# VectorE takes four kinds of TensorE's products out of PSUM one gather slot later

### What does this kernel compute?

```python
proj = x @ w_in                    # ua, va, q, k, v, r, gk_low, g_a, g_b
y_a = gelu(ua) * z                 # z: causal 128x128 spatial gate over LN(gelu(va)), plus b_s
y_b = silu(r) * o_norm             # o: gated linear attention with a recurrent state
m  = sigmoid(g_a) * (y_a @ w_br_a) + sigmoid(g_b) * (y_b @ w_br_b)
x1 = LN(alpha * x + m @ w_o)
# per token: 8 heads x 16 experts, product keys, top 16
h  = gelu(einsum('thkd,td->thk', u_tab[idx], x1))
x2 = LN(alpha * x1 + einsum('thk,thkd->td', gate * h, v_tab[idx]))
x3 = x2 + (p @ w_pe) * sigmoid(x2 @ w_pg)
```

### What does the change do?

Group 1's `ot`, `brb`, `z` and `bra` get a `take` entry one slot after their `job`, as `wo` has it. That entry stands behind the next slot's dot in VectorE's order. The count by which others know that VectorE is done (`DVE_DONE`) is made from VectorE's new order, where it came from the order of the jobs.

```diff
+TAKEN = ("wo", "ot", "brb", "z", "bra")
...
     takes = {}
     for (n, k), events in behind.items():
         for e in events:
-            if e[:3] == ("job", 1, "wo"):
+            if e[0] == "job" and e[1] == 1 and e[2] in TAKEN:
                 takes.setdefault(divmod(TOPK * n + k + 1, TOPK), []).append(("take", e))
     for at, events in takes.items():
         behind[at] = events + behind.get(at, [])
...
-DVE_DONE = {e: n + 1 for n, e in enumerate(e for e in JOB if e[2] in ON_DVE and not late(e))}
+FIRST_ROWS = [(0, "wo", i, 0) for i in range(4)]
+
+
+def on_arrival(e):
+
+    if e[0] != "job" or e[2] not in ON_DVE or late(e) or e[2] in ("row", "pe"):
+        return False
+    return e[1:] in FIRST_ROWS if e[2] == "wo" else not (e[1] == 1 and e[2] in TAKEN)
+
+
+def dve_jobs():
+
+    for e in PLAN:
+        if on_arrival(e):
+            yield e
+        elif e[0] == "take":
+            yield e[1]
+        elif e[0] == "sample dot":
+            yield from (("job", 1, "row", e[1], half) for half in range(2))
+
+
+DVE_DONE = {e: n + 1 for n, e in enumerate(dve_jobs())}
...
                 if what == "job":
-                    if e in DVE_DONE and e[2] not in ("row", "pe") and e[2] != "wo" or e[1:] in FIRST_ROWS:
+                    if on_arrival(e):
                         combine(e)
```

More of the change, by code:

```diff
@@ L336 @@
 ACT_DONE = {e: n + 1 for n, e in enumerate(e for e in JOB if e[2] not in ON_DVE or late(e))}
-DVE_DONE = {e: n + 1 for n, e in enumerate(e for e in JOB if e[2] in ON_DVE and not late(e))}
+FIRST_ROWS = [(0, "wo", i, 0) for i in range(4)]
[12 more added lines that the diff above has]
+DVE_DONE = {e: n + 1 for n, e in enumerate(dve_jobs())}
+assert len(DVE_DONE) == sum(e[2] in ON_DVE and not late(e) for e in JOB)
 JOB_AT = list(JOB)
-FIRST_ROWS = [(0, "wo", i, 0) for i in range(4)]
 BANKS = 3
```

### What did one profiled run look like?

One profiled execution on the slowest core, in us unless ns is written; L12 is line 12 of the kernel. 1 busy time (PEld: TensorE's weight loads), 2 busy tenths in 40 slices (PEclk: granted clock), 3 DMA queues, 4 the chain that ended last, 5 costly groups with the idle time before them and its releaser, 6 DMA issues.

```text
span 2013.1 us, 21007 instructions
## 1 busy us (share of the span) xinstructions
PE 1606.3 (80%) x7338; PEld 948.8 (47%) x7338; DVE 1160.9 (58%) x3034; ACT 426.2 (21%) x861; POOL 1003.5 (50%) x1069
## 2 busy tenths in 40 slices
PE   9999998999878789998968886575655666586577
PEld 7888887755644455665625541141311111131124
DVE  1110247776777556856676666666876667575422
ACT  2311211224322221421112130121211111211012
POOL 0000006455556456554655666666566666666553
PEclk9999999999978898999988999887887888898889
DMA  7336529899999999999998999989999999999885
GB/s 289 119 138 232 187 85 352 323 411 364 353 383 412 396 350 410 412 409 354 388 363 301 409 385 409 408 317 359 332 371 368 347 352 353 361 361 386 335 301 171
DMA packets 173190, 672.22 MB, mean 334 GB/s; under 512 B 20727, under 2 KB 24439, under 8 KB 159262
## 3 DMA queue, kind: packets, MB, share of 16 engines
q0 software_dynamic: 151520, 546.94, 71.2%
q1 hardware_dynamic: 21494, 123.88, 15.9%
q10 hardware_dynamic: 72, 0.07, 0.0%
HBM read 663.40 MB, written 7.41 MB: 333 GB/s over the span
## 4 chain that ended last, share of the span: by engine, by line
PE 47%; DVE 22%; issue 12%; another core or an unknown queue 8%; DMA 4%; POOL 4%; ACT 1%; SPq 0%; DVEq 0%; PEld 0%; PEldq 0%; POOLq 0%
PE PJ L1761 17%; DVE at L1495 10%; PE PJ L1634 9%; PE PJ L1618 7%; PE Y L1809 5%; DMA at<-in_u_tab,idx 2%; POOL at L786 2%; PE PJ L1645 2%; POOL at L768 2%; DVE at L1362 1%; DMA at<-in_v_tab,idxV 1%; PE PJ L1657 1%; DVE inds L1361 1%; DVE inds L1364 1%
## 5 line engine op out<-in xcount | busy, mean ns | idle before, releaser
L768 POOL DMA_INDIRECT at<-in_u_tab,idx x512 | 487.1, 951 | 605.4 <-DVEq L1380 297.6
L1495 DVE CUSTOM_DVE_ANT_0 at<-at,XD 128x1024 f32<-128x1024 f32 x512 | 610.8, 1215 | 129.1 <-DMA at<-in_u_tab,idx 89.9
L786 POOL DMA_INDIRECT at<-in_v_tab,idxV x512 | 485.6, 948 | 359.3 <-PE Y L1809 139.6
L1809 PE MATMUL Y<-at,at 128*32 128x512 f32 x1920 | 483.1, 672 | 124.2 <-DMA at<-in_v_tab,idxV 73.9
L1761 PE MATMUL PJ<-at,at 128*128 128x264 f32 (+2 forms) x1920 | 417.5, 377 | 13.3 <-issue 5.8
L1761 PEld LDWEIGHTS PJ<-at,at 128*128 128x128 f32 x1920 | 348.6, 194 | 87.5 <-issue 24.9
L1809 PEld LDWEIGHTS Y<-at,at 128*32 128x32 f32 x1920 | 103.3, 118 | 441.3 <-issue 271.5
L1634 PE MATMUL PJ<-at,at 128*128 128x256 f32 (+2 forms) x960 | 230.3, 396 | 15.5 <-issue 12.8
L1634 PEld LDWEIGHTS PJ<-at,at 128*128 128x128 f32 (+2 forms) x960 | 170.3, 181 | 72.9 <-issue 30.4
L1618 PE MATMUL PJ<-at,at 128*128 128x256 f32 (+1 forms) x640 | 147.3, 388 | 4.8 <-issue 4.7
L1618 PEld LDWEIGHTS PJ<-at,at 128*128 128x128 f32 (+1 forms) x640 | 110.2, 174 | 41.7 <-issue 13.9
(11 more groups left out here) (280 smaller groups left out, 1424.9 us busy)
## 6 DMA issues: line engine op xcount, KB each, us to landing
at<-in_w_blk SPq DMA_DIRECT2D x72, 1024.0 KB
at<-in_w_q SPq DMA_DIRECT2D x16, 1024.0 KB, 6.8
at<-in_w_o SPq DMA_DIRECT2D x8, 1024.0 KB, 6.9
at<-in_u_tab,idx POOLq DMA_INDIRECT x512
at<-in_v_tab,idxV POOLq DMA_INDIRECT x512
at<-in_state SPq DMA_DIRECT2D x4, 1024.0 KB, 8.7
out_st_s<-at SPq DMA_DIRECT2D x4, 1024.0 KB
at<-in_w_pg SPq DMA_DIRECT2D x2, 2048.0 KB
```

The source lines that it names most:

```text
L768: pool.indirect_dma_start(ubuf[slot], None, u_tab, bass.IndirectOffsetOnAxis(rows_of, 0)).then_inc(u_in[slot], 16)
L786: pool.indirect_dma_start(vbuf[slot], None, v_tab, bass.IndirectOffsetOnAxis(rows_of, 0)).then_inc(v_in[slot], 16)
L1495: v.tensor_tensor_reduce(out=t, in0=t, in1=XD[:, :], scale=1.0, scalar=0.0, op0=ALU.mult, op1=ALU.add, accum_out=hraw[:, n % 2, k:k + 1]). ...
L1809: last = mm(Y[32 * c:32 * c + 32, s, :], wpadV[d // PAIR % 2][:, g, :], vbuf[slot][:, 512 * s:512 * s + 512], start=False, stop=final)
```

### What were the times without the change?

| | |
|---|---|
| time, median of 3 (range) | 1857.79 us (1855.26 to 1862.65) |
| span of the profiled execution | 2013.1 us |
| PE, DVE, POOL, ACT busy | 80%, 58%, 50%, 21% of the span |
| one dot on VectorE (L1495, 512 of them) | 1.215 us |
| gathers of u and v (L768, L786, 512 each) | 951 and 948 ns of GpSimd each |
| DMA over the span | 334 GB/s |
| mean granted TensorE clock | 0.900 |

### What was expected?

The DMA queues were taken to bound the stage, along with three engines tied by program order. 10 us gained where DMA's rate falls, minus 2 us of later products, gave 8 us net: 1850 us, 8 times in 10 between 1829 and 1863.

### What happened to the run time?

About level: a run takes 0.29% more time than it did.

The kernel takes 1863.25 us after the change (17 runs, 1859.20 to 1864.72) against 1857.79 us before (17 runs, 1854.63 to 1862.65): a ratio of 1.0029, 95% interval 1.0022 to 1.0037. It is slower by some 5.5 us.

A forecast was written before the change was run, and what follows sets the result against it.

The forecast's parts named there:

- DMA bounds the stage, and most of VectorE's waiting is covered: At brb's products DMA moves 395 and 412 GB/s; VectorE's long waits there are mostly covered by gathers already queued.
- 10 us to be won where DMA's rate falls: Stretches 500 to 550, 750 to 800, 900 to 950 us: some 10 of 15 us lacking counted as gain.
- The 15 us of slack: Lacking against 412 GB/s: 7.3 us at 500 to 550 us, 2.1 at 750 to 800, 5.9 at 900 to 950.
- 2 us to be lost where brb waits for the last ot and bra for the last z: TensorE's waits, 1.8 us (brb) and 4.1 us (bra), each end up to 1.2 us later: 2 us against.
- The strongest way to the other side: Takes behind dots awaiting gathers free three product banks later; TensorE loses half a microsecond on some 25 products, 13 us: 1871 us.

The follow-up runs named there:

- the second profile of before: Another profile of the unchanged kernel, taken because the first (2013.1 us) came from a disturbed execution; it spans 1851.2 us.
- all six changed kernels' profiles: One profile each of the kernel after and of five variants with other takes of ot, brb, z, bra late; ratios 1.0005 to 1.0035 against before.

### Why was the prediction wrong?

**The outcome.** The forecast was 1850 us, faster by 8 us, with a range of 1829 to 1863 us. Measured were 1863.25 us, slower by 5.5 us: the direction was wrong, and the time lies 0.25 us above the range. That the ratio of 1.0029 falls within 0.5%, to which a chance of 0.40 was given, does not save the sum: its gain did not come, and its loss came at another product.

**The main cause.** The late taking of ot (the transposed outputs of the linear attention) makes most of the loss: with ot alone taken one slot later the kernel took 1862.03 us (ratio 1.0024, interval 1.0014 to 1.0034), and with all of the change but ot 1859.99 us (1.0005, 0.9995 to 1.0015). Within ot, the last product has the largest part that a run tells apart: late alone it cost a ratio of 1.0014 (1.0003 to 1.0024), two slots late 1.0035 (1.0021 to 1.0048). Its new place lies behind a state update of the sample tokens that waits 6.65 us for a load from HBM; three products on, TensorE's third outer product for that state waits 7.03 us for the bank, the sums over gathered rows start at 572.63 in place of 564.75 us, and DMA falls from 417 to 290 GB/s for 20 us.

**DMA bounds the stage, and most of VectorE's waiting is covered.** Right. From 700 to 950 us, where brb, z and bra are taken, DMA moved 411 GB/s before and 410 after. VectorE's waits for those products, from 700 to 1000 us, fell from 39.4 to 29.4 us (13.2 + 16.0 + 10.2, then 6.7 + 12.8 + 9.9), while its waits for gathered rows in the same stretch rose from 25.8 to 36.6 us. No time came of it that the runs tell from nothing.

**10 us to be won where DMA's rate falls.** This step failed first. The 15 us of slack were read from a disturbed profile of 2013.1 us, 8% over the timed runs. In one of 1851.2 us the three stretches move 392, 411 and 411 GB/s; by the same sum, (412 - 392) / 412 x 50 = 2.4 us and 0.1 us twice, there are 2.7 us. The gain of 10 us was not there to be had. A profile that is 8% longer than its timed runs does not show where a DMA-bound kernel has room.

**2 us to be lost where brb waits for the last ot and bra for the last z.** Wrong in place, and too small. The 1.8 us that were read as brb's wait for ot were those of a product of gb (a gate of the input projection) for the bank of the first ot, at 567 us of the disturbed profile; brb needs the small ot of the sample tokens, which is taken at 684 us in the kernel after, some 40 us ahead of brb's first take. The 4.1 us between z and bra were the disturbed profile's: in undisturbed ones it was 0.3 us before and after, and none between ot and brb shows. The sum asked which product uses ot's data, and passed over which product uses ot's bank: three products on, an outer product. It also counted one dot (1.2 us) between arrival and take, where for the last large ot a wait for the state, 6.65 us, stood there as well.

**The strongest way to the other side.** A bank freed later was named as the way to 1871 us, by half a microsecond on each of some 25 products. The mechanism was the right one, the spread was not: for bra's take TensorE waits 1.8 us before and after, for z's 0.3 us, and for brb's no wait shows; the loss sat at ot, above all at one product. That TensorE was busy 49 of 50 us, where the others are taken, cost nothing that shows. The Trainium skill, "Trainium Kernel Development and Optimization", section "Performance Expectations", calls matmul busy time a bad measure of how close a kernel is to roofline, because matmuls are pipelined; the trace agrees on the pipelining: a matmul of the sums counts 641 ns in the mean where 16 of them run through in 1.94 us.

**What stays open.** The rest of ot (ratio 1.0024 with all of it late, 1.0014 with the last alone) and brb, z and bra have shares too small to be told from zero one by one. That the later start of the sums empties the gathers was read from the traces and from the step between one and two slots (in all six changed kernels' profiles what is missing from DMA from 570 to 590 us, 1.8 to 6.7 us, agrees within 0.6 us with what is lost from dot 87 to dot 111); no run took the state's wait itself away, since the state is loaded into the buffer that the last ot is made from. Why the second profile of before keeps 391 GB/s from 650 to 670 us, where the other kernels fall to 324 to 345, is open too.

### What carries over to other kernels?

Before an evacuation is moved later, list what the moved instruction now stands behind on its own engine, waits for transfers above all, and look up which product reuses its bank, not only which one reads its data. Here one product out of all, put behind a wait of 5 to 7 us for a load, was about half of the loss, and the load itself could only start when that product was complete. And where DMA already runs at the best rate that its stages show, an engine that waits less for one partner waits more for the next: check the stage's GB/s in a profile whose span agrees with the timed runs before counting the wait as a gain.

### What did the runs show of the hardware?

The wide product of gb behind the first ot, the same 16 matmuls each time, took 3.83 us in the second profile of before, where TensorE had waited 1.8 us ahead of it, and 5.41 us in the kernel after, where it had waited 4.1 us. The stretch of that product in the second profile of before (granted clock third from the end):

```profile
546.30:550.20 3.90, 3.86 (x20) 3.06 (x24) 3.90 (x7) 0.24 (x1) 2.82 (x4) 1.00 1.01 409
```

And in the kernel after:

```profile
549.20:554.70 5.50, 5.46 (x20) 4.17 (x24) 4.19 (x8) 0.01 (x1) 2.92 (x4) 0.70 1.01 406
```

A clock of 1.00 is 2.4 GHz throughout; 0.70 is a mean over a part at 2.4 and a part at 1.2 GHz. But the longer wait doesn't settle which clock is granted, and the lower one isn't the change's. The last wide product of r, ahead of the first ot and so ahead of all that the change moves, stood behind an idle time of 3.1 us in both profiles. It took 5.52 us in the second profile of before:

```profile
535.50:541.00 5.50, 5.50 (x20) 4.11 (x23) 5.07 (x14) 5.41 (x13) 2.22 (x3) 0.69 1.03 409
```

And 3.83 us in the kernel after:

```profile
537.20:541.10 3.90, 3.85 (x20) 3.05 (x24) 3.66 (x12) 3.82 (x9) 2.28 (x3) 1.00 1.03 411
```

So each profile has one of the two products at the lower mean clock, and together they take 9.35 and 9.24 us. With ot on arrival and only brb, z and bra late it is as in the kernel after: 3.83 us for r, then a wait of 2.95 us and 5.51 us for gb. The Trainium skill, "TensorE: Matmul & The Clock Gate", Part 1, section "What's actually happening", says that the throttled clock is the default and activity releases it. The trace agrees in that both slow products stand behind idle time; behind the same 3.1 us the product of r ran at 0.69 and at 1.00, so the length of a pause alone does not tell what the product behind it costs.
